# The tail of an encoder block with its weights and inputs split in two parts, three products of four

## The edit

A weight tile is rounded to fp32r by ScalarE (its high part), and what the rounding took off is subtracted on VectorE (every third tile) or GpSimd (the other two), rounded as well (its low part). Four places hold the parts; ScalarE works three tiles ahead. Inputs are split in the same way, 172 columns of high beside 172 of low, by ScalarE and VectorE, item after item as they come. For each of the eight row blocks TensorE multiplies the high weights by both parts at once (344 columns) and the low weights by the high part (172 columns), all into one bank; low by low is left out. VectorE adds the two halves of the bank before anything else is done with it (total). A slot of the ring is loaded again when its tile has been split. The square of the up stage moves from ScalarE and VectorE to one VectorE instruction. The buffers of the delta phase are freed ahead of the tail to make room. The calls of the two phases pass the new arguments on.

```diff
+class Split:
+    def __init__(self, core, ctx, stream, att, att_done):
+        self.stream, self.att, self.att_done = stream, att, att_done
+        self.n_first = 5
+        self.spans = [slice(0, self.n_first), slice(self.n_first, KT)]
+        room = lambda name, *shape: sb(core.nc, ctx, "tw_" + name, [P, *shape], F32R)
+        self.more, late = [room("last_" + name, D_MODEL) for name in ("high", "low")], room("inputs1", KT - self.n_first, 2, OWN)
+        self.inputs = [room("inputs0", self.n_first, 2, OWN), late]
+        self.parts = [room(name, AHEAD, D_MODEL) for name in ("high", "low")]
+        self.S = core.named("tw_high", "tw_low_vector", "tw_low_gpsimd", "tw_input_high", "tw_input", "tw_att")
+    def by_vector(self, t):
+        return t % 3 == 1
+    def place(self, part, t):
+        i = t % WAYS
+        return self.parts[part][:, i, :] if i < AHEAD else self.more[part][:, :]
+    def input(self, k):
+        return self.inputs[0][:, k] if k < self.n_first else self.inputs[1][:, k - self.n_first]
+    def high(self, e, t):
+        w = self.stream.weights(e, NB + t, 1)[:, 0, :]
+        if t >= WAYS:
+            self.stream.done(e, NB + t - WAYS)
+        e.activation(self.place(0, t), w, ACT.Copy).then_inc(self.S.tw_high, 1)
+    def low(self, e, t):
+        e.wait_ge(self.S.tw_high, t + 1)
+        w = self.stream.slot(NB + t)
+        done = self.S.tw_low_vector if self.by_vector(t) else self.S.tw_low_gpsimd
+        e.tensor_tensor(self.place(1, t), w, self.place(0, t).bitcast(F32), ALU.subtract).then_inc(done, 1)
+    def ready(self, e, t):
+        n = sum(self.by_vector(i) == self.by_vector(t) for i in range(t + 1))
+        e.wait_ge(self.S.tw_low_vector if self.by_vector(t) else self.S.tw_low_gpsimd, n)
+    def weights(self, e, t):
+        self.ready(e, t)
+        return [self.place(part, t).rearrange("p (k c) -> p k c", k=KT) for part in range(2)]
+    def att_high(self, e, i):
+        if i == 0:
+            self.att_done(e)
+        e.activation(self.inputs[i][:, :, 0, :], self.att[:, self.spans[i], :], ACT.Copy).then_inc(self.S.tw_input_high, 1)
+    def att_low(self, e, i):
+        own = self.inputs[i]
+        e.wait_ge(self.S.tw_input_high, i + 1)
+        e.tensor_tensor(own[:, :, 1, :], self.att[:, self.spans[i], :], own[:, :, 0, :].bitcast(F32), ALU.subtract).then_inc(self.S.tw_input if i else self.S.tw_att, 1)
+    def att_ready(self, e, k):
+        if k == 0:
+            e.wait_ge(self.S.tw_att, 1)
+        elif k == self.n_first:
+            e.wait_ge(self.S.tw_input, 1)
+    def input_high(self, e, i):
+        e.wait_ge(self.S.tw_input_high, i + 3)
+    def input_ready(self, e, i):
+        e.wait_ge(self.S.tw_input, i + 2)
...
+        sq, r, M, y = wide("sq"), wide("r"), wide("merged"), wide("y")
...
+        mids = [sb(nc, ctx, f"tl_mid{i}", [P, KT, 2, OWN], F32R) for i in range(NFF // KT)]
...
+        def mid(f):
+            return mids[f // KT][:, f % KT]
+        def place(i):
+            if i < I_O or I_UP <= i < I_DOWN:
+                return second[:, i % KT]
+            return mid(i - I_DOWN) if I_DOWN <= i < I_GATE else split.input(i % KT)
+        def item(i):
+            if i < I_O:
+                return o_sum[:, i, :], None
+            if i < I_UP:
+                return M[:, i - I_O, :], None
+            if I_DOWN <= i < I_GATE:
+                return squared[:, (i - I_DOWN) % 3, :], None
+            gain = (G_MLP if i < I_DOWN else G_PLE) + i % KT
+            return hT[:, i % KT, :], ct["gains"][:, gain:gain + 1]
+        def input_of(kind, k):
+            return both(split.input(k) if kind == "attn" else place(FIRST_ITEM[kind] + k))
...
         @block.sync
         def _(e):
             for J in range(NB + stream.slots, NB + NB2):
-                stream.load(e, J)
+                split.ready(e, J - NB - stream.slots)
+                stream.load_now(e, J)
             for q in range(4):
                 own = slice(q * KT // 4, (q + 1) * KT // 4)
                 e.wait_ge(S.tl_y, (q + 1) * KT // 4)
...
             def tile(t):
                 kind, j = TILES_E[t]
-                w = stream.weights(e, NB + t, KT)
-                x, ready, base = INPUT[kind]
+                wh, wl = split.weights(e, t)
                 q, last = (j % DOWN_PARTS, DOWN_PARTS - 1) if kind == "down" else (0, 0)
                 if q == 0:
-                    bank_free(e, NO[t] - 4)
+                    after(e, S.tl_taken, NO[t] - 3)
                 for k in range(KT):
-                    if ready is not None and j == 0:
-                        e.wait_ge(ready, base + k + 1)
-                    if kind == "down" and j < DOWN_PARTS:
-                        e.wait_ge(S.tl_mid, KT * q + k + 1)
-                    ins = e.matmul(bank(t), w[:, k, :], x[:, KT * q + k, :], start=(k == 0 and q == 0), stop=(k == KT - 1 and q == last))
+                    if kind == "attn":
+                        if j == 0:
+                            split.att_ready(e, k)
+                    elif j == 0 or (kind == "down" and j < DOWN_PARTS):
+                        split.input_ready(e, FIRST_ITEM[kind] + KT * q + k)
+                    x = input_of(kind, KT * q + k)
+                    final = k == KT - 1 and q == last
+                    if final:
+                        e.matmul(bank(t)[:, 0:OWN], wl[:, k, :], x[:, 0:OWN], start=False, stop=False, skip_group_check=True)
+                    ins = e.matmul(bank(t), wh[:, k, :], x, start=(k == 0 and q == 0), stop=final, skip_group_check=True)
+                    if not final:
+                        ins = e.matmul(bank(t)[:, 0:OWN], wl[:, k, :], x[:, 0:OWN], start=False, stop=False, skip_group_check=True)
                 ins.then_inc(stream.used, 1)
             e.wait_ge(chain.dl_updated, 2 * len(CHAIN))
...
-                e.activation(x[:, k, :], hT[:, k, :], ACT.Copy, scale=ct["gains"][:, gain + k:gain + k + 1]).then_inc(S.tl_scaled, 1)
+            def input_high(i):
+                own, gain = item(i)
+                e.wait_ge(S.tl_item, i + 1)
+                to = place(i)[:, 0, :]
+                scale = {} if gain is None else {"scale": gain}
+                e.activation(to, own, ACT.Copy, **scale).then_inc(split.S.tw_input_high, 1)
+            def square(n, k):
                 after(e, S.tl_sum_full, n)
                 e.activation(sq[:, k, :], hT[:, k, :], ACT.Square).then_inc(S.tl_h_sq, 1)
...
             e.wait_ge(chain.dl_o_done, len(OWN_CHUNKS))
+            split.att_high(e, 1)
             e.activation(flat(sq), flat(o_sum), ACT.Square).then_inc(S.tl_squared, 1)
             for t, (kind, j) in enumerate(TILES_E):
+                if t + AHEAD < NB2:
+                    split.high(e, t + AHEAD)
                 if t == 1:
                     e.wait_ge(S.tl_norm_full, 1)
                     e.activation(by_pair(r[:, :, :]), pairs, ACT.Ln, bias=ct["eps"][:, 0:1], scale=1.0 / P).then_inc(S.tl_logged, 1)
                     e.wait_ge(S.tl_logged, 1)
                     e.activation(flat(r), flat(r), ACT.Exp, scale=-0.5).then_inc(S.tl_rooted, 1)
-                if kind == "o":
-                    h_part(0, j, x_mlp, G_MLP)
+                if kind == "attn" and 3 <= j < 7:
+                    for k in range(2):
+                        input_high(I_BRANCH + 2 * (j - 3) + k)
+                elif kind == "branch":
+                    input_high(I_O + j)
+                elif kind == "o":
+                    input_high(I_UP + j)
+                    square(0, j)
                 elif kind == "up":
                     if j == 2:
                         inverse(0, -2.0)
-                    stream.done(e, NB + t)
-                    after(e, S.tl_mid, j - 1)
-                    e.activation(positive[:, j % 2, :], bank(t), ACT.Relu).then_inc(S.tl_positive, 1)
+                    input_high(I_DOWN + j)
                 elif kind == "down" and t in ends:
-                    h_part(1, j // DOWN_PARTS, x_ple, G_PLE)
+                    input_high(I_GATE + j // DOWN_PARTS)
+                    square(1, j // DOWN_PARTS)
                 elif kind == "gate2":
                     if j == 0:
                         inverse(1, -1.0)
...
+        @block.gpsimd
+        def _(e):
+            split.att_low(e, 0)
+            for t in range(NB2):
+                if not split.by_vector(t):
+                    split.low(e, t)
         @block.vector
...
-            def scaled_output(t, m, by):
+            def total(t):
                 own = tmp[:, NO[t] % 2, :]
-                e.tensor_tensor(own, bank(t), by, ALU.mult).then_inc(S.tl_taken, 1)
-                e.wait_ge(S.tl_taken, m + 1)
+                stream.done(e, NB + t)
+                e.tensor_reduce(own, bank(t).rearrange("p (i t) -> p t i", i=2), AX_X, ALU.add).then_inc(S.tl_taken, 1)
+                e.wait_ge(S.tl_taken, NO[t] + 1)
                 return own
+            def input_low(i):
```

(90 more changed lines are left out.)

20 lines of the change are left out of this document (11 added, 9 removed).

## The computation

```python
merged = jax.nn.sigmoid(gate_dn) * (o_dn @ w_dn_branch) + jax.nn.sigmoid(gate_at) * (attention @ w_attn_branch)
h = h + merged @ w_o
hm = rms_norm(h, norm_mlp) @ w_up                       # 1024 -> 4096
h = h + jnp.square(jax.nn.relu(hm)) @ w_down            # 4096 -> 1024
gate = jax.nn.sigmoid(rms_norm(h, norm_ple) @ w_ple_gate)
h = h + gate * (pe @ w_ple)
```

## Baseline

| | before |
|---|---|
| time, median of 3 runs | 856.4 us (842.73 to 857.07) |
| the profiled execution, its own time | 841.19 us |
| its span (slowest core) | 839.4 us |
| PE busy | 787.4 us (94%) |
| DVE, ACT, POOL busy | 459.4, 319.0, 264.3 us |
| 620 to 840 us: PE, DVE, ACT, POOL busy | 215.47, 32.59, 31.41, 0.00 us |
| 620 to 840 us: granted clock, DMA share, rate | 1.00, 0.69, 205 GB/s |
| POOL product of 128x1024 elements (L1796), one | 1896 ns |

### Its profile

The page is one execution under the profiler, slowest core; times in us unless marked ns, Lnnn a source line. Parts: engine busy times, 40 slices in busy tenths (PEclk is TensorE's granted clock), DMA queues, the critical chain, the costliest instruction groups (busy, mean ns, idle before and its releaser), DMA issues.

```text
span 839.4 us, 13951 instructions; the slowest of 8 cores (832.6 to 839.4 us)
## 1 busy us (share of the span) xinstructions
PE 787.4 (94%) x5493; PEld 710.5 (85%) x5493; DVE 459.4 (55%) x819; ACT 319.0 (38%) x504; POOL 264.3 (31%) x255
## 2 busy tenths in 40 slices
PE   4998999999999998498999988999999999999998
PEld 2888988888888778487888877789999999999998
DVE  5589889989863332959999635454432111100003
ACT  6638875465454136524444433321110311100012
POOL 4230014434312440019999636886000000000000
PEclk9999999999999999889999999999999999999999
DMA  7402224444784569694232599953067777777770
GB/s 231 109 26 76 66 75 97 109 87 76 152 142 106 93 120 297 217 238 157 76 101 79 181 105 215 210 143 82 6 198 225 226 200 228 225 225 228 223 228 35
DMA packets 81740, 124.07 MB, mean 148 GB/s; under 512 B 34188, under 2 KB 54623, under 8 KB 81299
## 3 DMA queue, kind: packets, MB, share of 16 engines
q1 hardware_dynamic: 71659, 92.84, 43.3%
q10 hardware_dynamic: 10016, 30.33, 13.9%
HBM read 105.43 MB, written 15.97 MB: 145 GB/s over the span
## 4 chain that ended last, share of the span: by engine, by line
PE 76%; DVE 9%; DMA 5%; ACT 5%; issue 3%; POOL 1%; SPq 1%; ACTq 0%; POOLq 0%; DVEq 0%
PE psum L2042 27%; PE psum L718 19%; PE psum L1467 7%; PE psum L1500 3%; DVE w_shared L971 3%; PE psum L1477 2%; PE psum L682 2%; PE psum L1681 2%; PE psum L1862 2%; PE psum L1834 2%; DMA sv_mats<-dn_systems 2%; PE psum L1844 1%; PE psum L690 1%; PE psum L1687 1%; PE psum L667 1%
## 5 line engine op out<-in xcount | busy, mean ns | idle before, releaser
L971 DVE SCALAR_TENSOR_TENSOR w_shared<-wd_acc,ct_taps,w_shared 128x171 f32<-128x171 f32 x288 | 120.9, 486 | 3.7 <-ACT w_shared L775 2.7
L718 PE MATMUL psum<-u_hi,wa_hi 128*128 128x352 f32 (+1 forms) x408 | 99.8, 353 | 13.6 <-DVE wa_lo L269 12.1
L718 PEld LDWEIGHTS psum<-u_hi,wa_hi 128*128 128x128 f32 (+1 forms) x408 | 65.8, 186 | 35.1 <-issue 28.9
L718 PE MATMUL psum<-u_hi,wa_lo 128*128 128x352 f32 (+1 forms) x408 | 88.7, 325 | 0.0
L718 PE MATMUL psum<-u_lo,wa_hi 128*128 128x352 f32 (+1 forms) x408 | 88.4, 325 | 0.0
L718 PEld LDWEIGHTS psum<-u_lo,wa_hi 128*128 128x128 f32 (+1 forms) x408 | 68.7, 185 | 1.5
L718 PEld LDWEIGHTS psum<-u_hi,wa_lo 128*128 128x128 f32 (+1 forms) x408 | 68.5, 185 | 1.4
L1168 POOL TENSOR_TENSOR sv_work<-sv_rest,sv_mats 120x210 f32<-120x210 f32 (+43 forms) x56 | 46.4, 828 | 67.4 <-DMA sv_rest<-in_c_unit 63.1
L1168 DVE TENSOR_TENSOR sv_work<-sv_mats 128x55 f32<-128x55 f32 (+27 forms) x55 | 50.3, 915 | 1.4
L1171 DVE TENSOR_TENSOR sv_mats<-sv_mats,sv_work 128x55 f32<-128x55 f32 (+27 forms) x55 | 49.0, 890 | 1.9
L1171 POOL TENSOR_TENSOR sv_rest<-sv_rest,sv_work 120x210 f32<-120x210 f32 (+43 forms) x56 | 48.5, 866 | 4.4
(11 more groups left out here) (288 smaller groups left out, 1565.6 us busy)
## 6 DMA issues: line engine op xcount, KB each, us to landing
w_shared<-in_weights SPq DMA_DIRECT2D x62, 512.0 KB, 4.7
w_stage<-in_weights SPq DMA_DIRECT2D x28, 512.0 KB, 4.7
w_shared<-in_weights ACTq DMA_DIRECT2D x23, 512.0 KB, 5.2
w_stage<-in_weights ACTq DMA_DIRECT2D x21, 512.0 KB, 6.6
wb_tiles<-in_weights SPq DMA_DIRECT2D x13, 512.0 KB, 4.7
dl_v<-dn_v SPq DMA_DIRECT2D x21, 256.0 KB, 7.3
dl_k<-dn_k ACTq DMA_DIRECT2D x34, 128.0 KB, 4.3
wd_kT<-in_x SPq DMA_DIRECT2D x8, 528.0 KB, 6.4
```

What stands on the lines that cost most here:

```text
L718: ins = e.matmul(acc_bank(t, b)[0:m, 0:SPAN], w[:, k, :], xs[:, k, b * SPAN:(b + 1) * SPAN], start=(k == 0 and n == 0), stop=(k == KT - 1 ...
L971: ins = e.scalar_tensor_tensor(own, acc_slot(t, sl, o) if is_query(t) else acc_of(sl, o), ct["taps"][:, conv_no(t), sl, PAD + o:PAD + o + ...
```

## On the chip

Run time went up by 8.9%.

| | before | after |
|---|---|---|
| time, median of all executions | 855.64 us (10) | 926.57 us (8) |
| ratio after to before | | 1.0886, 95% interval 1.0797 to 1.0974 |
| span of core 7 | 839.4 us | 912.3 us |
| core 7: PE, DVE, ACT, POOL busy | 787.4, 459.4, 319.0, 264.3 us | 804.4, 643.7, 418.1, 430.0 us |
| up stage, one weight tile | 2.41 us | 3.36 us |

The change costs 9%.

What follows compares the result with a forecast made beforehand. The prediction took TensorE to bound the kernel from 604 us to the end. Gains and losses by stage summed to 12 us lost at most, of which it took 4, giving 860 us, between 828 and 878.

Steps and rivals of the forecast that it cites:

- GpSimd takes two tiles of three and keeps up: In the tail, GpSimd subtracts two of every three weight tiles and keeps pace; no cost to VectorE was counted.
- The weight subtraction on VectorE: In the tail, VectorE's subtraction for a weight tile was put at 1.42 us.
- TensorE's part: In the tail, a weight tile takes TensorE 2.2 us instead of 2.33; 96 tiles give back some 11 us.
- The loop of VectorE and ScalarE: In the 32 up tiles, program order makes a three-tile loop of 7.6 us, 2.5 a tile; up loses 6 us.
- The branch and o stages: Branch and o tiles have a longer loop still than up and lose another 6 us.
- The down stage: The down tiles, with one sum in four, gain 4 us.
- The start, the gating burst and the hand-overs: Longer hand-overs between stages, the start and the burst of gating on VectorE cost about 6 us.
- The last stage, gate2: The attn and gate2 tiles together gain 2 us.
- The other side: In the tail, short product 0.08 us, looser loop, tile 1.9 us: kernel near 822 us; faster by over 2% had chance 0.25.

## Looking back

### Why the prediction was wrong

The prediction said 860 us, between 828 and 878, and gave "within 2%" one chance in two. Measured were 926.57 us and a ratio of 1.089.

**The step that failed is "GpSimd takes two tiles of three and keeps up".** By its own time GpSimd did keep up: two subtractions of 2.4 us to every three tiles, for which TensorE needs 6.45 us. What the step put at nothing, without a reason, is what these instructions do to VectorE. The main cause of the measured outcome: a VectorE instruction with two inputs in SBUF stands still until GpSimd's running instruction ends, so that 0.34 us of work took up to 2.4 us, and in the up stage, where such instructions set the pace, a tile took 3.36 us instead of 2.41. With GpSimd's subtraction cut to 16 of 1024 columns, VectorE's busy time for the same instructions fell from 645.6 to 555.6 us, and the kernel took 842.5 us where the changed kernel took 919 on the same chip; it was then 3.2% faster than the kernel before, which however was granted only 0.95 of the clock on that chip; 842.5 us is no less than the 841 us that the kernel before reached on the first. With GpSimd nearly as busy (instructions of 1.89 us) but on a buffer that nobody waits for, it took 889 us: the standstill alone accounts for about 47 us of those 77. How much of the other 30 us is longer standstill, and how much tiles that wait for GpSimd's own 2.4 us, stays open; the chain of waits through the tail of core 7 has 181.5 us of VectorE and 12.1 us of GpSimd in it. With one of the inputs moved to PSUM and GpSimd's work untouched, the moved instructions took 0.33 to 0.35 us without exception, and the kernel 885 us.

The Trainium skill states this in "SBUF — State Buffer", section "Who interferes with whom": a VectorE instruction with two inputs in SBUF takes the second through a read interface that GpSimd also uses, contends with a GpSimd instruction that reads SBUF, and whoever starts first holds it for the whole instruction. The traces agree in the effect: 0.34 to 2.4 us with both inputs in SBUF, 0.332 to 0.346 us with one of them in PSUM, 501 to 518 ns for the sum out of PSUM, and a wait to the end of the instruction that began first. Through which interface an input is read no trace shows.

The trace of the kernel before had shown it. The weight subtraction on VectorE was read with its mean, 1.42 us; that line's instructions in the profile before:

```profile
L269 DVE TENSOR_TENSOR wa_lo<-w_stage,wa_hi x17: 1208/1224/4064, 10.0 to 265.6; 128x1024 fp32r<-128x1024 f32 x17
```

A median of 1.22 us and one of 4.06. The timeline before, at that one, GpSimd and then VectorE:

```profile
43.29 4.00 POOL L1117 TENSOR_TENSOR u_own<-u_own,wd_rstd 128x1408 f32<-128x1408 f32 x1 [16.87 <-DVE w_shared L961]
```

```profile
43.13 1.24 DVE L950 TENSOR_TENSOR wd_acc<-psum,wd_rstd 128x1056 f32<-128x1056 f32 x1
44.30 4.06 DVE L269 TENSOR_TENSOR wa_lo<-w_stage,wa_hi 128x1024 fp32r<-128x1024 f32 x1
```

GpSimd runs to 47.29. VectorE's instruction out of PSUM, which had begun first, takes its usual 1.24 us; the one with both inputs in SBUF begins beside GpSimd's and ends 1.07 us after 47.29, about its own length. That the mean lay above the median was a wait, not a cost.

**TensorE's part held.** The prediction took 2.2 us for a tile of eight products of 344 and eight of 172 columns, the short one held by its weight load of 0.12 us. In the down stage, with GpSimd nearly idle, a tile took 2.15 us, 0.27 us a pair. One pair of that run, in the up stage, from long product to long product:

```profile
720.27 0.35 PE L2156 MATMUL psum<-tl_inputs,tw_high 128*128 128x344 f32 x1
720.46 0.24 PE L2158 MATMUL psum<-tl_inputs,tw_low 128*128 128x172 f32 x1
720.54 0.35 PE L2156 MATMUL psum<-tl_inputs,tw_high 128*128 128x344 f32 x1
```

The weight loads of these products begin 0.11 and 0.16 us apart, by turns. The Trainium skill ("TensorE: Matmul & The Clock Gate", section "LDWEIGHTS (loading the stationary operand)") gives a load as its columns divided by 1.2 in ns, 107 ns for 128; the trace agrees, with 108 ns for the shorter of these distances.

**The loop of VectorE and ScalarE was drawn rightly and sized too long.** The prediction had 7.6 us for three up tiles; without standstill they took 6.49 us. The terms that were off: VectorE's weight subtraction 1.15 us from its start to the next start, not 1.42; the hand-overs 0.02 to 0.03 us each, not 0.1; and instructions that begin before the one ahead has ended. With the right sizes the loop is about as long as TensorE's 6.45 us, and up would have gained a little, as it did with GpSimd nearly idle (2.33 us a tile against 2.41).

**The branch and o stages** were to lose 6 us by a longer loop; they lost 9.6 and 10.0 us. With GpSimd nearly idle they took 18.4 and 21.8 us, against 19.1 and 18.2 before, which is 2.9 us more over both; the other 17 came with GpSimd.

**The down stage** was to gain 4 us and lost 2.2. A tile took 2.38 us instead of the 2.15 that it takes with GpSimd nearly idle. Here VectorE's standstill is the smaller part. The update of the hidden state was stretched to a median of 2.4 us:

```profile
L2311 DVE TENSOR_TENSOR ak_raw<-ak_raw,tl_tmp x8: 336/2390/2437, 814.5 to 881.2; 128x172 f32<-128x172 f32 x8
```

But with one of its inputs in PSUM it took 0.33 us, and a tile still took 2.31. With no tile waiting for GpSimd's long instruction a tile took 2.17. So most of this stage's loss is GpSimd's own subtraction in the path of a tile: when VectorE's own weight subtraction had just begun, GpSimd's took 3.35 to 3.40 us instead of 2.4. The prediction's "keeps up" failed in this second way too, though by a few us only.

**The start, the gating burst and the hand-overs** were put at 6 us. The first product came 4.7 us later, 2.5 of them from ahead of the tail, and attn took 8.6 us more, of which 4.2 us are the eight gating instructions (6.76 us for what took 2.56, beside GpSimd's subtractions). The last stage, gate2, was to gain with attn 2 us together and lost 6.6: three of its VectorE instructions of 0.34 us were stretched to 2.4 and 2.5 us, which is nearly all of it, and with GpSimd nearly idle it took 19.9 us against 20.6 before.

**The rest of the sum.** The terms added to 12 us lost, of which the prediction took 4, as the loop might be shorter; even the whole 12 would have given 868 us. The other side, a time near 822 us, rested on a short product that costs only its 172 columns, 0.08 us, beside 0.157 for the long one; a pair would then take 0.24 us, and it took 0.27.

### What to carry to other kernels

Before giving GpSimd a share of VectorE's work, ask which VectorE instructions will run beside it: those with two inputs in SBUF wait for the whole of GpSimd's running instruction, however short they are themselves. If such short instructions lie in the loop that sets the pace, give them one operand in PSUM, or cut GpSimd's instruction into pieces (34 and 32 of 919 us here); to leave GpSimd idle and let VectorE do all the work gained 12 us, in one execution. None of the three brought back the time before, so count the wait in before the work is split at all. And in a profile compare the median and the longest of a group before its mean is used as a duration: a few long ones show a wait that the change may multiply.

### What was not expected of the hardware

- The blocking goes both ways: a GpSimd subtraction that began 0.05 us after a VectorE product of 1.59 us with both inputs in SBUF took 3.82 us instead of 2.4 (617.74 us, core 7 of the changed kernel).
- GpSimd needed 2.34 us at the least for 1024 columns written as fp32r from two inputs, and 1.88 to 1.89 us for a subtraction of 1024 columns written as float32. VectorE took 1.23 us for the former.
- Where TensorE has gaps it was granted less clock: 0.92 in the up stage of the changed kernel (700 to 805 us), 1.00 in that of the kernel before (665 to 740 us), which has none. At 749.73 it begins a tile after 2.13 us without work; a pair takes 0.27 us at first and 0.50 us from 751.25 on, about the ratio of the two levels, 2.4 and 1.2 GHz. It did not lengthen the loop there, in which TensorE has no part.
- The kernel before differs by chip: 0.99 of the clock and 841 us at the least on one, 0.95 and 866 us at the least on the other, while the changed kernel took 914 us at the least on the one and 916 on the other.
